# Output projection of a decoder layer: two halves of the contraction over four PSUM banks

**Profile.** The page is one execution under the profiler, slowest core; times in us unless marked ns, Lnnn a source line. Parts: engine busy times, 40 slices in busy tenths (PEclk is TensorE's granted clock), DMA queues, the critical chain, the costliest instruction groups (busy, mean ns, idle before and its releaser), DMA issues.

```text
span 1187.1 us, 13235 instructions
## 1 busy us (share of the span) xinstructions
PE 1094.7 (92%) x5309; PEld 527.3 (44%) x5309; DVE 242.4 (20%) x412; ACT 189.7 (16%) x353; POOL 112.8 (10%) x209
## 2 busy tenths in 40 slices
PE   8999999999999988998898889989999998889887
PEld 7788898663334332432343324323433432233222
DVE  6548643151001010100110101101110100010001
ACT  5334444031101000100010001000110110010000
POOL 2110000200110001000100010001000110100000
PEclk9999899998999999999999999999999999999999
DMA  8635135958999999999999999999999999999996
GB/s 280 243 117 204 72 114 215 392 224 292 422 428 427 428 428 427 428 429 428 430 427 430 427 430 427 431 426 431 426 424 430 428 430 427 430 428 428 427 428 273
DMA packets 47695, 440.24 MB, mean 371 GB/s; under 512 B 5952, under 2 KB 8592, under 8 KB 22960
## 3 DMA queue, kind: packets, MB, share of 16 engines
q1 hardware_dynamic: 46864, 438.61, 88.8%
q10 hardware_dynamic: 800, 1.18, 0.3%
HBM read 438.71 MB, written 1.07 MB: 370 GB/s over the span
## 4 chain that ended last, share of the span: by engine, by line
PE 49%; DMA 37%; ACT 1%; issue 1%; DVE 0%; SPq 0%; DVEq 0%
DMA ring<-in_w_gate_up 37%; PE ps L1485 23%; PE ps L1510 8%; PE ps L1226 3%; PE ps L1444 3%; PE ps L1519 2%; PE ps L1397 2%; PE ps L1362 2%; PE ps L1321 1%; PE ps L1296 1%; PE ps L1458 1%; PE ps L1472 1%; PE ps L1308 1%; PE ps L1452 0%; PE ps L1166 0%
## 5 line engine op out<-in xcount | busy, mean ns | idle before, releaser
L1510 PE MATMUL ps<-ring,reg_r 128*64 128x512 f32 x1024 | 226.8, 594 | 9.6 <-ACT reg_r L774 9.6
L1485 PE MATMUL ps<-ring,reg_b 128*64 128x512 f32 x768 | 185.5, 632 | 48.9 <-DMA ring<-in_w_gate_up 48.9
L1125 DVE TENSOR_SCALAR reg_r<-ps 128x512 f32<-128x512 f32 x32 | 22.1, 692 | 757.8 <-PE ps L1485 757.8
L1510 PEld LDWEIGHTS ps<-ring,reg_r 128*64 128x64 f32 x1024 | 83.6, 137 | 130.6 <-issue 125.5
L1485 PEld LDWEIGHTS ps<-ring,reg_b 128*64 128x64 f32 x768 | 56.2, 145 | 173.9 <-issue 106.7
L1485 PE MATMUL ps<-ring,reg_a 128*64 128x512 f32 x512 | 114.1, 596 | 2.9 <-DMA ring<-in_w_gate_up 2.9
L769 ACT ACTIVATE reg_r<-reg_r 128x512 f32<-128x512 f32 x32 | 20.2, 630 | 477.3 <-DVE reg_r L1125 477.3
L602 POOL TENSOR_TENSOR vals_r<-halves,vals 128x128 fp32r<-128x128 f32 x31 | 12.4, 401 | 771.0 <-PE ps L1452 771.0
L1485 PEld LDWEIGHTS ps<-ring,reg_a 128*64 128x64 f32 x512 | 35.1, 137 | 72.7 <-issue 67.0
L1485 PE MATMUL ps<-reg_a,reg_b 128*64 128x512 f32 x256 | 57.8, 594 | 4.4 <-DMA reg_a<-in_w_gate_up 4.4
L1485 PE MATMUL ps<-gates,reg_a 128*64 128x512 f32 x256 | 57.8, 593 | 3.8 <-DMA gates<-in_w_gate_up 3.8
(11 more groups left out here) (214 smaller groups left out, 987.5 us busy)
## 6 DMA issues: line engine op xcount, KB each, us to landing
ring<-in_w_gate_up SPq DMA_DIRECT2D x80, 2048.0 KB, 23.8
ring<-in_w_down SPq DMA_DIRECT2D x63, 2048.0 KB, 21.7
reg_b<-in_w_gate_up SPq DMA_DIRECT2D x16, 2048.0 KB, 23.7
gates<-in_w_gate_up SPq DMA_DIRECT2D x16, 2048.0 KB, 25.6
reg_a<-in_w_gate_up SPq DMA_DIRECT2D x16, 2048.0 KB, 27.3
ring<-in_w_in SPq DMA_DIRECT2D x11, 2048.0 KB, 8.6
ring<-in_w_out SPq DMA_DIRECT2D x2, 2048.0 KB, 10.5
xres<-in_x SPq DMA_DIRECT2D x4, 512.0 KB, 12.5
```

The lines of the kernel that those rows point to most:

```text
L1125: dve.tensor_scalar(glu_g, bank(4), LIMIT, None, ALU.min).then_inc(g_ok, 1)
L1485: mm = pe.matmul(bank(4 + w)[n * SLOTS:(n + 1) * SLOTS, :], xT[k // 4][:, k % 4, u * SLOTS:(u + 1) * SLOTS], slot[:, at_c:at_c + BANK], st ...
L1510: last = pe.matmul(bank(6)[n * SLOTS:(n + 1) * SLOTS, :], midT[:, b, j, :], slot[:, b * D + n * BANK:b * D + (n + 1) * BANK], start=(j == ...
```

**Timings so far.**

- median of 3 runs: 1187.91 us (1184.53 to 1188.91)
- profiled execution: 1188.84 us, its span 1187.1 us
- TensorE busy (PE): 1094.7 us, 92% of the span
- DMA: 440.24 MB, mean 371 GB/s; 422 to 430 GB/s in most slices after the tenth
- chain that ended last, by engine: PE 49%, DMA 37%
- the same, by line: expert weights `ring<-in_w_gate_up` 37%, PE L1485 23%, PE L1510 8%, PE L1397 2%

**Computes.**

```python
merged = gate[..., :D] * (o_a @ w_branch_a) + gate[..., D:] * (o_b @ w_branch_b)
x = x + merged @ w_out                       # the stage that the change touches
h = rmsnorm(x, ln2_g)
logits = h @ w_router + b_router             # 32 experts
top_v, top_i = lax.top_k(logits, 4)
gate = softmax(top_v)
# per expert e, on the tokens routed to it:
gu = xb @ w_gate_up[e] + b_gate_up[e]        # 1024 x 2048
mid = (clip(u) + 1) * (g * sigmoid(1.702 * g))
y = mid @ w_down[e] + b_down[e]              # 1024 x 1024
```

**Modification.** The loop over the contraction becomes the outer one: all four banks take blocks 0 to 3, then all four take blocks 4 to 7. After the first pass TensorE raises a new semaphore, and SyncE loads chunk 4 of expert 0 into slot 2 on it; chunk 5, into slot 3, still waits for the four complete banks. The transposes of a completed bank come after two matmuls of the next bank instead of after four. The new line that makes the semaphores gives two of them each other's names; the variables are used as their names say.

```diff
-        mT_ok, wo_ps, x1_ok = sem("mT_ok"), sem("wo_ps"), sem("x1_ok")
+        mT_ok, wo_half, wo_ps, x1_ok = sem("wo_half"), sem("mT_ok"), sem("wo_ps"), sem("x1_ok")
...
             expert_load(sp, 1, 2, True)
+            sp.wait_ge(wo_half, 1)
+            expert_load(sp, 0, 4, False)
             sp.wait_ge(wo_ps, 2 * TT)
-            expert_load(sp, 0, 4, False)
             expert_load(sp, 0, 5, False)
...
-            for i in range(2 * TT):
-                t, n = i // 2, i % 2
-                for k in range(KB):
-                    if i == 0:
-                        pe.wait_ge(mT_ok, k + 1)
-                    if i and k == KB // 2:
-                        turn_x1(i - 1)
-                    w = ring[home(NIN + 2 + k // 4)[0]]
-                    last = pe.matmul(bank(i), mT[:, k, t * P:(t + 1) * P],
-                                     w[:, (k % 4) * D + n * BANK:(k % 4) * D + (n + 1) * BANK],
-                                     start=(k == 0), stop=(k == KB - 1))
-                last.then_inc(wo_ps, 1)
-                if i == TT:
-                    route(0)
+            for kh in range(2):
+                for i in range(2 * TT):
+                    t, n = i // 2, i % 2
+                    for k in range(kh * KB // 2, (kh + 1) * KB // 2):
+                        if i == 0:
+                            pe.wait_ge(mT_ok, k + 1)
+                        if kh and i and k == KB // 2 + 2:
+                            turn_x1(i - 1)
+                        w = ring[home(NIN + 2 + kh)[0]]
+                        last = pe.matmul(bank(i), mT[:, k, t * P:(t + 1) * P],
+                                         w[:, (k % 4) * D + n * BANK:(k % 4) * D + (n + 1) * BANK],
+                                         start=(k == 0), stop=(k == KB - 1))
+                    if kh:
+                        last.then_inc(wo_ps, 1)
+                    if kh and i == TT:
+                        route(0)
+                if kh == 0:
+                    last.then_inc(wo_half, 1)
```

**Predicted.** The prediction took the weight stream from the queue's issue at 269.49 us, at about 428 GB/s, to set the end; 0 us for the prefetch plus 1.8 us for the later chain gave 1189.6 us, range 1185 to 1193.5.

**Effect.** The kernel needs nearly the same time, 0.29% more.

| | before | after |
|---|---|---|
| median of 20 runs each | 1187.96 us (1183.34 to 1190.69) | 1190.37 us (1188.18 to 1194.62) |
| profiled execution, its span | 1188.84 us, 1187.1 us | 1189.78 us, 1188.0 us |

The ratio is 1.0029, with a 95% interval of 1.0017 to 1.0040. The changed kernel is slower by 0.3%: the ratio makes that some 3.4 us of 1188, and the two medians differ by 2.4 us.

What follows compares the result with a forecast made beforehand.

Steps and rivals of the forecast that it cites:

- The early load is worth nothing: On the DMA queue at the projection: 2 MB land earlier, but nobody was waiting for them; worth 0 us.
- The add of bank 3 comes 1.8 us later: On VectorE: bank 2's transposes wait for two more products, about 1.8 us, so the add starts 1.8 us later.
- The sum of 1.8 us: Whole kernel: 0 us for the prefetch plus 1.8 us for the later chain to the queue's restart.
- a clearly slower end: TensorE's gap grows from about 2 to 4 us, clock stays 1.2 GHz: 5 us more, 1195 us; over 0.5% slower: 0.06.
- No measurable change, 1189.6 us: Whole kernel: likeliest time 1189.6 us, tilted about two microseconds slower; chance of staying within 0.5%: 0.91.
- The end moves with the first load of expert 2: From the queue's issue at 269.49 us weights stream at about 428 GB/s; the end follows that issue, not the prefetch.

**Why the prediction was right, and which term was too small.**

The main cause of the measured outcome, 1190.37 us against 1187.96 us and a ratio of 1.0029 (1.0017 to 1.0040): the transposes of each finished bank come two matmuls later. ScalarE copies the transposes of bank 2 before it normalises the first tokens, VectorE's `low_part(0)` (the exact normalised values less the rounded ones) waits for that, and the add of the residual to bank 3 stands behind it in VectorE's program. So the add came 1.70 us later, TensorE idled 3.32 us for it instead of 1.62 us, and its clock fell to half behind the gap. With that delay alone, on the old order and with no load moved, the kernel took 1192.4 us, ratio 1.0035 (1.0020 to 1.0051), and the time from the start of the projection to the first weight load of expert 2 was 51.05 us, exactly that of the changed kernel, against 47.86 us before. With `low_part(0)` moved behind the add, the changed kernel was at 0.9997 (0.9984 to 1.0010), with 47.38 us in that stretch.

- **The early load is worth nothing: right.** The argument was that nobody waited for it, since the queue is idle again before TensorE frees the next slot. The load was issued 30.6 - 13.7 = 16.9 us earlier, counted from the start of the projection, and the queue then stood idle for the ten microseconds from 260 on. With only that load put back to the end, the ratio was 1.0026 (1.0014 to 1.0038), the same within the noise, which leaves room for up to 2 us either way.
- **The add of bank 3 comes 1.8 us later: right.** The prediction had the transposes of bank 2, and with them the add, wait for two matmuls more. The add came 1.70 us later, two matmuls of about 0.86 us each, and TensorE's last projection matmul ended when it did before.
- **The sum of 1.8 us: too small, and this is the term that was mis-sized.** The prediction put the time between the add and the restart of the weight loads down as unchanged. It left the clock out of the sum and kept it for a clearly slower end, at 5 us and 1195 us, where TensorE's gap grows from about 2 to 4 us. The gap did grow, and the clock did fall: 0.50 in 255 to 260 us instead of 0.68, after a gap on TensorE of 3.32 instead of 1.62 us. It cost 1.49 us more than before between the add and the first load of expert 2, so the time from the start of the projection to that load grew by 3.19 us, 0.27% of the run, which agrees with the ratio. With 12 throw-away matmul calls (matmuls whose results nobody reads) put into the gap the add was as late, but the clock stayed at 1.00, the 51.05 us fell by 2.07 us, and the ratio was 0.9998 (0.9985 to 1.0012). The clock was back at 0.85 in 260 to 265 us and at 1.00 behind that, so the loss never grew to the 5 us of the slower case. The Trainium skill, "TensorE: Matmul & The Clock Gate", the section "HAM oscillation — how this bites in real kernels", tells the same kind of loss, there with a wait for DMA: the wait makes TensorE's work behind it start cold. This case's trace agrees, with router matmuls of 3.46 us behind the gap and 2.03 us where the gap was filled.
- **No measurable change, 1189.6 us: the time was close, the word was not.** The sum itself gives 1187.91 + 1.8 = 1189.7 us. The median came 0.8 us above the 1189.6 us and inside the range of 1185 to 1193.5 us, and within 0.5% of before. But the change is clear of noise; only the size kept it under the bound.
- **The end moves with the first load of expert 2: the totals fit it, the single traces do not.** The kernels with 3.2 us or more on the way to that load were at 1.0026 to 1.0035, those with 1.1 us more or 0.5 us less at 0.9997 and 0.9998. But behind it the two traces differ twice more: the one before lost 3.03 us by 295 us, with a clock of 0.57 in 280 to 285 us, the one after 2.02 us later on. The queue did not stream at 428 GB/s from that load on, as the prediction had it: in the kernel before it moved 295 to 331 GB/s in 270 to 280 us and 223 GB/s in 285 to 290 us.

What stays open is what the stream does with a few microseconds. In the four profiles in which the clock also dipped between 820 and 835 us (the changed one, the one with the late transposes alone, and both with `low_part(0)` moved), 1.9 to 3.4 us more went by between the first down-projection load of expert 1 and the end than in the other three (894.25 to 895.59 us against 892.24 to 892.40), with the DMA rate under 380 GB/s near 865 us. By 292 us both kernels with `low_part(0)` moved were 3.5 us ahead of the profile before, 3.0 us of it by the dip from 280 us on in the profile before, which neither of them has, and in total they were ahead by 0.3 per mille, known to 1.3 to 1.7 per mille. Whole executions point the same way: of 31 of the kernel before, the eight that took 1183.1 to 1184.8 us had a mean granted clock of 0.986 to 0.991, the other 23 one of 0.976 to 0.986, and none of the 20 of the changed kernel was under 1188.18 us. How much of the 0.3% is the 3.19 us itself, and how much is where the clock falls later, is therefore not separated. No run isolated what sets these dips off.

**What to carry to other kernels.**

A prefetch is worth the wait that it ends: look at what the queue is waiting for after the prefetched load, and if it is idle again before its next issue, starting earlier buys nothing. When a loop is turned round, follow each thing that hangs between its steps: the loop's own time was unchanged here, and two matmuls more in front of a small transpose cost 3 us through the fixed order of another engine. Where such a delay lengthens a gap on TensorE, the price of the lower clock behind it belongs in the sum, not only in the worst case; filling the gap, or moving the call that holds the wait, brought the total back to that of the kernel before.

**What the runs showed of the hardware.**

- What followed a gap on TensorE went with its length, in one profile of each kernel: after 0.42 and 0.60 us the clock stayed up, after 1.62 us (before) the router matmuls still ran in 2.02 us and the throw-away matmuls behind them took 4.33 us instead of 2.70, after 3.32 us the transposes themselves were slow already (1.05 us for 0.65), in all three kernels with that gap.
- A gap just ahead is not the only thing that a fall of the clock came with. In the kernel before TensorE shows as busy for the whole of 255 to 285 us, and the clock was 1.00 in 275 to 280 us and 0.57 in 280 to 285 us. In the changed kernel the same matmuls ran at 1.00.
- How long the low clock lasted differed between three kernels with the same gap of 3.32 us, one profile of each: 22 throw-away matmul records took 4.04 and 4.08 us in two and 5.04 us in the third, 2.70 us at full clock.
- The weight stream ran at 428 GB/s from HBM to SBUF, for all of 300 to 800 us in the kernel before. The Trainium skill, "DMA: Bandwidth & Descriptors", the section "Where 436 GB/s comes from", has a fabric ceiling of 435 GB/s and says that for such transfers the HBM side binds at about 358 GB/s, which it works out as half of a stack's bandwidth, for two cores. This case's trace is close to the first and above the second. The measurement decides for one core at work; no run here had two.
